# ScalarE's squares of the row norms in a weight area of their own, in a hybrid decoder layer on eight cores

**Profile.** One profiled execution on the slowest core, in us unless ns is written; L12 is line 12 of the kernel. 1 busy time (PEld: TensorE's weight loads), 2 busy tenths in 40 slices (PEclk: granted clock), 3 DMA queues, 4 the chain that ended last, 5 costly groups with the idle time before them and its releaser, 6 DMA issues.

```text
span 3149.0 us, 54042 instructions; the slowest of 8 cores (3127.1 to 3149.0 us)
## 1 busy us (share of the span) xinstructions
PE 2808.7 (89%) x17917; PEld 1496.3 (48%) x18232; DVE 1557.0 (49%) x2805; ACT 1311.5 (42%) x2943; POOL 334.2 (11%) x347
## 2 busy tenths in 40 slices
PE   3667777899998999799999999898799999999999
PEld 3444433345554555456565656444444444444444
DVE  3567788447756776334233333326424435243445
ACT  2456777944444444446465555216421111211110
POOL 2211111012222222100000000000000100001000
PEclk8898999999999999899999999999999999999999
DMA  8435221382148213376435442682454453635443
GB/s 178 140 98 120 81 72 50 88 160 67 58 111 138 70 58 85 110 159 130 133 113 135 126 138 98 197 142 41 64 78 74 70 92 54 106 56 84 78 71 117
DMA packets 181690, 317.78 MB, mean 101 GB/s; under 512 B 25520, under 2 KB 126768, under 8 KB 174000
## 3 DMA queue, kind: packets, MB, share of 16 engines
q0 software_dynamic: 119776, 117.87, 26.2%
q1 hardware_dynamic: 61648, 196.43, 18.7%
HBM read 395.98 MB, written 36.18 MB: 137 GB/s over the span
## 4 chain that ended last, share of the span: by engine, by line
PE 69%; ACT 10%; DVE 9%; issue 6%; DMA 5%; ACTq 0%; DVEq 0%; SPq 0%; POOL 0%; POOLq 0%
PE ps L222 45%; PE ps L1339 13%; PE fr_lg L564 3%; ACT R L640 2%; PE fr_sm L576 2%; DVE A L1098 2%; DVE Wh L296 2%; PE ps L1403 2%; PE ps L1390 2%; DVE X L647 1%; DMA X<-w_in 1%; DMA Wh<-w_in 1%; DMA X<-xnTs 1%; ACT X L600 1%; ACT lf L974 1%
## 5 line engine op out<-in xcount | busy, mean ns | idle before, releaser
L222 PE MATMUL ps<-Wh,Wh 128*128 128x512 bf16 x3510 | 776.6, 380 | 8.3 <-ACT Wh L1941 1.8
L222 PEld LDWEIGHTS ps<-Wh,Wh 128*128 128x128 bf16 x3584 | 351.0, 98 | 428.3 <-issue 10.4
L1339 PE MATMUL ps<-Wh,X 128*128 128x512 bf16 x1929 | 460.4, 381 | 33.7 <-DVE knp L1505 21.4
L2144 DVE TENSOR_TENSOR X<-ps,X 128x512 f32<-128x512 f32 x256 | 176.8, 692 | 474.5 <-PE ps L222 439.3
L222 PE MATMUL ps<-Wh,X 128*128 128x512 bf16 (+1 forms) x1760 | 353.9, 352 | 16.2 <-DMA Wh<-w_in 7.0
L1981 ACT ACTIVATE hx<-ps 128x512 f32<-128x512 f32 x128 | 76.4, 597 | 691.1 <-PE ps L222 691.1
L640 ACT ACTIVATE R<-fr_lg,absw 128x1024 bf16<-128x1024 f32 (+1 forms) x320 | 308.2, 1031 | 52.8 <-PE fr_lg L564 46.6
L222 PE MATMUL ps<-X,Wh 128*128 128x128 bf16 (+1 forms) x2048 | 291.0, 299 | 17.6 <-ACT kk L955 17.6
L1550 DVE TENSOR_TENSOR ptm<-ptb,maskT 128x512 bf16<-128x512 bf16 x288 | 122.3, 426 | 343.4 <-ACT ptb L1477 338.2
L1339 PEld LDWEIGHTS ps<-Wh,X 128*128 128x128 bf16 x2016 | 187.6, 98 | 219.1 <-issue 37.8
L222 PEld LDWEIGHTS ps<-Wh,X 128*128 128x128 bf16 x1824 | 176.3, 99 | 164.2 <-issue 18.7
(11 more groups left out here) (229 smaller groups left out, 3066.1 us busy)
## 6 DMA issues: line engine op xcount, KB each, us to landing
X<-xnTs SPq DMA_DIRECT2D x48, 2048.0 KB, 9.4
Wh<-w_down POOLq DMA_DIRECT2D x64, 512.0 KB, 11.2
xst<-xs SPq DMA_DIRECT2D x30, 1024.0 KB, 6.0
Wh<-w_in POOLq DMA_DIRECT2D x8, 2048.0 KB, 25.3
xnTs<-xr SPq DMA_DIRECT2D x32, 512.0 KB, 6.9
Wh<-w_up POOLq DMA_DIRECT2D x8, 2048.0 KB, 24.8
Wu<-w_up POOLq DMA_DIRECT2D x8, 2048.0 KB, 24.9
Wh<-w_in POOLq DMA_DIRECT2D x12, 1024.0 KB, 18.9
```

The costliest lines, as they stand in the source:

```text
L222: i = pe.matmul(ps, lhs(c), rhs(c), start=(c == 0), stop=(c == n - 1))
L1339: m = pe.matmul(bank(G)[:, :], x[:, G % 4, c, :], w[:, c, :], start=(c == 0), stop=(c == KC - 1))
L2144: dve.tensor_tensor(out=hres[qt][:, n * 512:(n + 1) * 512], in0=ps[3 + d % 3][:, :], in1=hres[qt][:, n * 512:(n + 1) * 512], op=ALU.add).t ...
```

**Old kernel.**

| | before |
|---|---|
| time, median of 3 runs | 3150.35 us |
| lowest | 3143.64 us |
| the profiled execution | 3150.59 us, span 3149.0 us (core 4, the slowest) |
| spans of the eight cores | 3127.1 to 3149.0 us |
| granted TensorE clock, mean of a core | 0.971 to 0.978 |
| busy share of the span: TensorE, VectorE, ScalarE, GpSimd | 89%, 49%, 42%, 11% |

**Task.**

```python
def rms_norm(x, gain):
    xf = x.astype(jnp.float32)
    y = xf * lax.rsqrt(jnp.mean(xf * xf, axis=-1, keepdims=True) + EPS)
    return (y * gain.astype(jnp.float32)).astype(x.dtype)

def hybrid_mixer(xn, w_in, ...):          # xn = rms_norm(x, norm_mix), 4096 x 2048
    (hq, hf, hi, hg, aq, ak, av, iq, ik, iw) = jnp.split(xn @ w_in, SPLIT_POINTS, axis=-1)
    y_h = hgrn2_group(hq, hf, hi, hg, ...)               # gated recurrence
    y_a = dsa_group(aq, ak, av, iq, ik, iw, ...)         # indexer, top-k keys, attention
    return jnp.concatenate([y_h, y_a], axis=-1) @ w_out

# in dsa_group, the indexer that picks the keys of a query
    logits = jnp.einsum('bthd,bsd->bths', q_idx, k_idx)                # 16 heads of 64
    idx_score = jnp.einsum('bth,bths->bts', w_idx, jax.nn.relu(logits))
    _, sel = lax.top_k(idx_score, 256)

# after the mixer
    h = h + memory_cross_attention(...)
    h = h + sqrelu_mlp(...)
```

**Change tried.** The Square writes its full-size output to the first 2,048 columns of the weight area `Wh[1]` and no longer to `xn[s % 2]`. ScalarE therefore no longer waits for the transposes of tile s-2 before it; VectorE takes that wait before its scale. ScalarE waits for its own last Square, as all Squares share one output. GpSimd's load of the recurrence's weights into `Wh[1]` moves from behind its signs of block 4 to behind those of block 7 and the last Square.

```diff
@@ stage_front
+        squares = Wh[1][:, 0:4, :].rearrange("p c n -> p (c n)")
@@ run_pool, in "for i in range(8)"
-                if i == 4:
+                if i == 7:
+                    pool.wait_ge(nsq, NT)
                     wload(Wh[1][:, :, :], w_in, C_HI, 512, h_w[1])
@@ act_norm(s)
             if s >= 2:
-                act.wait_ge(tp_pe, TPOS["T", s - 2, 1] + 1)
                 act.wait_ge(nrt, 2 * (s - 1))
-            act.activation(out=xn[s % 2], in_=xst[xslot(s)], func=AF.Square, scale=float(D ** -0.5),
+            if s >= 1:
+                act.wait_ge(nsq, s)
+            act.activation(out=squares, in_=xst[xslot(s)], func=AF.Square, scale=float(D ** -0.5),
                            accum_out=nss[s % 2][:, 0:1]).then_inc(nsq, 1)
@@ dve_scale(s)
             dve.wait_ge(nrt, 2 * s + 2)
+            if s >= 2:
+                dve.wait_ge(tp_pe, TPOS["T", s - 2, 1] + 1)
             dve.scalar_tensor_tensor(out=xn[s % 2], in0=xst[xslot(s)], ...
```

**Estimate beforehand.** The prediction took a loop of in-order waits, no engine saturated, to bound the first stage. Three quarters of TensorE's 48.5 us of waits for ScalarE, 36 us, came off the kernel's time: 3114 us, range 3094 to 3140.

**Effect.** New time over old: 0.9947, so faster.

| | before | after |
|---|---|---|
| time, median of 14 runs each | 3151.12 us | 3135.84 us |
| ratio after to before, 95% interval | | 0.9947 [0.993, 0.9963] |
| span of the profiled core 4 | 3149.0 us | 3136.2 us |
| first stage, from the first relu to the start of the recurrence, mean of 8 cores | 573.4 us | 557.2 us |
| granted TensorE clock, mean of a core | 0.971 to 0.978 | 0.976 to 0.980 |

Three of the 14 runs before and two of the 14 after were slow ones (3291 us and more), which the medians count and the ratio leaves out. The change makes the kernel 0.5% faster, some 16 us of 3151. All of it arises in the first stage: that is 16.2 us shorter in the mean of the eight profiled cores, and later stages keep the lead. On core 4 the next stage starts 20.8 us sooner and its span is 12.8 us shorter; single cores differ by such amounts from one execution to the next.

What follows compares the result with a forecast made beforehand.

Steps and rivals of the forecast that it cites:

- the arc lies on the loop that paces the stage: First stage: the path transpose, Square, 1/rms, relu, next logits lies in the bounding loop of in-order waits; the change removes it.
- 3.2 us for each norm: First stage: chain from transpose's end to logits, 4.24 us, less about 0.9 us of TensorE's needed work, some 3.2 us.
- 48.5 us as the limit, and three quarters of it as the gain: TensorE's waits for ScalarE from 100 to 560 us, 48.5 us, cap the gain; three quarters taken, 36 us.
- VectorE keeps some of the gain: First stage: TensorE's waits for VectorE's copy, 48.3 us, stay; VectorE, at eight tenths towards 500 us, keeps some gain.
- the moved wait and the moved load cost nothing: Transposes of tile s-2 already precede VectorE's scale; the Wh[1] load lands in about 25 us, with some 100 us left.
- the gain is carried to the end: The first stage's gain, 36 us, carries through to the kernel's end, since later stages only start sooner.

**Why the prediction was right in its direction and wrong in its size.**

The prediction was 3114 us, 36 us below the kernel before, in a range of 3094 to 3140. Measured were 3135.84 us and a gain of 0.5%, some 16 us: inside the range, faster as forecast, but less than half of the gain.

**The main cause of the measured outcome** is that TensorE had work of its own behind the transpose, so that ScalarE's wait for the transposes cost it little. With that wait in place, the arc from the end of a transpose to the logit that needs the relu behind the norm took 4.0 us; for 2.6 us of it TensorE worked on a logit, a sum and a projection that needed nothing from the norm, and it stood still for 1.4 us. From 100 to 560 us it stood still some 13 times behind a norm, 15.0 us in the mean of the eight cores. The change brought that to 2.8 us. Over the whole first stage TensorE's waits for ScalarE fell by 12.4 us, its waits for VectorE rose by 4.3 us, and its matmuls took 8.2 us less, at a granted clock of 0.930 against 0.919: together 16 us. With the wait alone put back into the changed kernel the ratio to the kernel before was 1.0001 [0.9981, 1.0021], so the gain goes with the wait; the rest of the change moves the time by no more than 6 us either way. Why the matmuls took less time stays open: with the wait put back they took 422.5 us, against 424.1 before and 415.9 after, which speaks for a consequence of the shorter waits but does not show it.

**Right: the arc lies on the loop that paces the stage.** It was said that the logits behind a norm wait for the transpose, the Square, 1/rms and the relu in turn, and that taking the arc out makes the kernel faster by less than 2%. It did.

**Wrong: 3.2 us for each norm.** The prediction took 0.9 us off the arc for TensorE's own work and saw itself confirmed by ScalarE's idle time, 63.0 us in 20 gaps, 3.15 us each. Both were misread. The work was 2.6 us, as the timeline of TensorE shows and the chain of waits does not: a chain lists only what released what, and leaves out what TensorE did meanwhile. The logit at the end of the arc was not the next one: another had followed the transpose at once. And ScalarE's idle time was no measure of the loss. With the Square cut to 128 of its 2,048 columns, and the wait left in, ScalarE still waited 57.9 us for transposes from 100 to 560 us (59.2 us before), and the kernel was 0.9937 [0.9916, 0.9957] of the time before, the same gain as the change.

**The term that was mis-sized: 48.5 us as the limit, and three quarters of it as the gain.** The 48.5 us are TensorE's waits for the relu from 100 to 560 us on one core, whatever held the relu up. Sorted by what ScalarE did ahead, the waits of that core for ScalarE from 100 to 560 us are 60.8 us, copies of sums among them. The largest part stands behind the copy qz of the projection I, 23.7 us, and 22.9 us after the change; the copies of sums and of w_own hold another 19.1 us. Only 17.4 us belonged to norms, and 14.8 us of those came off. Three quarters of the right row would have given 13 us, close to the gain, but partly by luck: the waits, less what VectorE took back, gave 8 us, and the other 8 us are time of the matmuls, for which the prediction had no term.

**Right in kind: VectorE keeps some of the gain.** It took back 4.3 of 12.4 us, a third, where a quarter had been put. That VectorE does not limit the gain further is shown by the counting steps over half of the columns, 78.5 us less work for VectorE: with that in both kernels, the first stage of the changed one was shorter by 18.6 us (16.6 us over the six cores whose granted clock was not low), and by 16.2 us without. VectorE does pace other parts of the stage: in the kernel before, the shorter counting steps alone took the stage from 573.4 to 554.5 us.

**Right: the moved wait and the moved load cost nothing.** VectorE's scale is held up by no transpose in the changed kernel; as before, its idle time is ended by 1/rms (12.0 us before, 10.6 us after) and by the load of the gains. The load of the recurrence's weights into the area of the Squares was issued at 497.8 us and landed 18.8 us later (about 25 had been put), over 100 us before the recurrence began at 629.3 us. With the load late and the wait put back the time was that of before, within 6 us.

**Right: the gain is carried to the end.** The first stage is 16.2 us shorter in the mean of eight cores, the kernel about 16 us; what follows the first stage took 2491.3 us before and 2490.2 us after.

The Trainium skill, in the page "Perfetto Trace Analysis", section "Optimization Strategy", advises to find the gaps on the engine one optimizes for, and what each of them waits for. The traces agree: TensorE's gaps behind the norm, 15.0 us, bound what the change could take off its waits, 12.3 us, while the gaps of ScalarE, 63.0 us, gave the wrong size.

**What to carry to other kernels.**

Before a wait is priced, look at what the pacing engine does while the awaited work runs, in its timeline and not in the chain: the price is the arc less that work, here 4.0 less 2.6 us. A row of waits for a line names only the last releaser; sort its waits by what stood ahead of that releaser before taking the sum as a limit, here 48.5 us, while 17.4 us hung on the norms. Compare busy times too, on all cores: half of the gain here lay in the matmuls, and a sum over the waits of one core that comes out at the measured gain can do so by chance. And idle time that a change removes from an engine which does not pace the stage tends to come back at its next wait, here 59.2 us gone and 49.3 us new on one core.

**What the runs showed of the hardware.**

ScalarE's Square of 2,048 float32 columns took 1,910 ns, over 128 columns 310 ns: 0.83 ns for a column and 0.20 us fixed, by these two sizes, and the read of its accumulator takes 186 ns of its own at either size. The Trainium skill, page "ScalarE: Activation LUTs", section "Rules for kernel authors", gives about 0.83 ns for an element and about 0.3 us for each ACTIVATE that reads its bias from a column in memory. The slope agrees; the Square here has no such bias, and its fixed part, 0.20 us, is smaller.

VectorE's counting step did not shrink in proportion to its columns: 2,073 ns in the mean before and 1,139 ns with half of them, 102 ns above half of 2,073.
